# Queries of two steps projected together, with keys first: an attention and ConvFFN layer

## The edit

The queries of steps 2b and 2b+1 are projected together in block b. The main matmul takes 64 tokens as its stationary side and 256 weight columns as its moving side (128 before), and its two column halves of the array now hold the two steps (before, the two heads). The halo matmuls run over all eight parts of the input width for each of four (step, head) pairs; before, each head had two partial sums that a turning matrix added. Queries are copied, turned and rotated once per block instead of once per step. The first step's keys come first. Blocks 1 to 5 stand before the second head's keys of every even step, and the turn stands in the middle of a key projection. The chunk order is k0, q0, q1, k1, k2, q2, q3, k3 and so on. Chunks 4 to 7 get four more buffers: those of `raw_c`, which share their memory with `wh` and one `wl`, free until the first key split. `qpad` has three buffers and not two.

```diff
+BLOCKS = STEPS // 2
+def chunk_order():
+    order = []
+    for i in range(STEPS):
+        order += [("k", i)] + ([("q", i), ("q", i + 1)] if i % 2 == 0 else [])
+    return order
+QK = chunk_order()
+QK_CHUNKS = len(QK)
+CHUNK_OF = {what: n for n, what in enumerate(QK)}
 V0 = QK_CHUNKS
-XT_AT, MISC_AT = 6, 14
+XT_AT, MISC_AT = 7, 14
...
+SPLIT = [CHUNK_OF["k", i] for i, (_, g) in enumerate(STEP) if g] + list(range(V0, OUT0))
...
+EARLY = {4: RAWS + 1, 5: RAWS, 6: RAWS + 3, 7: RAWS + 2}
 def raw_slot(n):
+    if n in EARLY:
+        return EARLY[n]
     return n % RAW_A if n < QK_CHUNKS else SLOT[n]
...
+                elif before is not None and raw_slot(n) >= RAWS and before < QK_CHUNKS:
+                    sp.wait_ge(v_done, UNITS)
                 elif before in SPLIT_AT:
                     sp.wait_ge(low_ready, 2 * SPLIT_AT[before] + 2)
                 elif before is not None:
-                    i, keys = before // 2, before % 2
-                    sp.wait_ge(k_ready if keys else q_ready, 2 * i + 2 if keys else i + 1)
-                elif raw_slot(n) >= RAWS:
-                    sp.wait_ge(v_done, UNITS)
+                    what, i = QK[before]
+                    sp.wait_ge(k_ready if what == "k" else q_ready, 2 * i + 2 if what == "k" else i // 2 + 1)
+                elif n in EARLY:
+                    pass
...
-                load_chunk(XT_AT + half)
-            load_chunk(XT_AT + 2)
-            load_chunk(XT_AT + 3)
+            load_chunk(XT_AT)
+            load_chunk(XT_AT + 1)
             sp.dma_start(keytab[:, :, :], key_tab).then_inc(key_tab_loaded, 16)
-            for n in range(XT_AT + 4, MISC_AT):
+            for n in range(XT_AT + 2, MISC_AT):
                 load_chunk(n)
...
-            def project_q(i):
-                n = 2 * i
-                if i >= 1:
-                    pe.wait_ge(q_copied, i)
-                    loaded(n)
-                w = cols(raw(n))
+            def project_q(b):
+                if b >= 1:
+                    pe.wait_ge(q_copied, b)
+                w = [cols(raw(CHUNK_OF["q", 2 * b + x])) for x in range(2)]
                 for k in range(KT):
-                    if i == 0 and k % 4 == 0:
-                        pe.wait_ge(xw_loaded if k else xw_half, 16)
-                        pe.wait_ge(raw_in[0] if k else first_half, 16)
-                    for hh in range(2):
-                        mm(bank[hh * OWN:(hh + 1) * OWN, Q_BANK, 0:E], xw[:, k, 0:OWN], w[:, k, hh * E:(hh + 1) * E],
+                    for x in range(2):
+                        if k == 0:
+                            loaded(CHUNK_OF["q", 2 * b + x])
+                        mm(bank[x * OWN:(x + 1) * OWN, Q_BANK, 0:CW], xw[:, k, 0:OWN], w[x][:, k, :],
                            start=k == 0, stop=k == KT - 1, skip_group_check=True)
-                for a in range(KT // 2):
+                for k in range(KT):
                     for q in range(4):
-                        k, hh = (q % 2) * (KT // 2) + a, q // 2
-                        last = mm(bank[32 * q:32 * q + 32, Q_BANK, E:2 * E], xw[:, k, OWN:OWN + 32], w[:, k, hh * E:(hh + 1) * E],
-                                  start=a == 0, stop=a == KT // 2 - 1, skip_group_check=True)
+                        x, hh = q // 2, q % 2
+                        last = mm(bank[32 * q:32 * q + 32, Q_BANK, CW:CW + E], xw[:, k, OWN:OWN + 32], w[x][:, k, hh * E:(hh + 1) * E],
+                                  start=k == 0, stop=k == KT - 1, skip_group_check=True)
                 last.then_inc(q_ready, 1)
-            def project_k(i, hh):
-                n, t = 2 * i + 1, 2 * i + hh
+            def project_k(i, hh, turned=None):
+                n, t = CHUNK_OF["k", i], 2 * i + hh
                 _, g = STEP[i]
                 if t >= 2:
                     pe.wait_ge(k_terms, t - 1)
                 cs = slice(hh * E, (hh + 1) * E)
                 if g == 0:
-                    if hh == 0:
+                    if t >= 1:
                         loaded(n)
                     w = cols(raw(n))
                     for k in range(KT):
-                        last = mm(bank[:, K_BANK + hh, 0:WIN], w[:, k, cs], xw[:, k, :], start=k == 0, stop=k == KT - 1)
+                        if t == 0 and k % 4 == 0:
+                            pe.wait_ge(xw_loaded if k else xw_half, 16)
+                            pe.wait_ge(raw_in[0] if k else first_half, 16)
+                        if k == KT // 2 and turned is not None:
+                            turn_q(turned)
+                        last = mm(bank[:, K_BANK + hh, 0:WIN], w[:, k, cs], xw[:, k, :], start=k == 0, stop=k == KT - 1,
+                                  skip_group_check=True)
                     last.then_inc(k_ready, 1)
                     return
                 def ready(quarter):
-                    if quarter % 2 == 0:
+                    if hh == 0 and quarter % 2 == 0:
                         chunk_half(n)(quarter // 2)
-                    if i == FIRST_KEYS:
+                    if i == FIRST_KEYS and hh == 0:
                         pe.wait_ge(xt_low, quarter + 1)
+                    if quarter == 2 and turned is not None:
+                        turn_q(turned)
                 h3, l3 = (cols(t) for t in split(n))
                 three(bank[:, K_BANK + hh, 0:S],
                       [((h3[:, k, cs], l3[:, k, cs]), (xth[:, k, :], xtl[:, k, :])) for k in range(KT)],
-                      ready if hh == 0 else None, 4).then_inc(k_ready, 1)
-            def turn_q(i):
-                pe.wait_ge(q_copied, i + 1)
-                if i == 0:
+                      ready, 4).then_inc(k_ready, 1)
...
+            def turn_q(b):
+                pe.wait_ge(q_copied, b + 1)
+                if b == 0:
                     pe.wait_ge(ident_loaded, 16)
                     pe.wait_ge(tab_loaded, 16)
                 else:
 
-                    pe.wait_ge(q_terms, i)
-                qt = bank[:, QT_BANK, 0:2 * ROWS].rearrange("p (h n) -> p h n", h=2)
-                nc.tensor.transpose(qt[:, :, 0:OWN], qrow[:, i % 2, 0:E], ident[:, :])
-                mm(qt[:, :, OWN:], qrow[:, i % 2, E:], coretab[:, T_TURN:].rearrange("p (h n) -> p h n", h=2),
+                    pe.wait_ge(q_terms, b)
+                qt = bank[:, QT_BANK, 0:4 * ROWS].rearrange("p (x h n) -> p x h n", x=2, h=2)
+                for hh in range(2):
+                    nc.tensor.transpose(qt[:, :, hh, 0:OWN], qrow[:, hh * E:(hh + 1) * E], ident[:, :])
+                mm(bank[:, QT_BANK, 0:4 * ROWS].rearrange("p (q n) -> p q n", q=4)[:, :, OWN:], qrow[:, CW:],
+                   coretab[:, T_TURN:].rearrange("p (q n) -> p q n", q=4),
                    start=True, stop=True, skip_group_check=True).then_inc(q_turned, 1)
...
-                    q = qpad[:, i % 2, hh, :, :]
+                    q = qpad[:, i % 3, hh, :, :]
...
-            for i in range(STEPS):
-                project_q(i)
-                project_k(i, 0)
-                turn_q(i)
-                if i >= 1:
-                    scores(i - 1)
+            project_k(0, 0)
+            project_k(0, 1)
+            project_q(0)
+            for i in range(1, STEPS):
+                project_k(i, 0, 0 if i == 1 else None)
+                scores(i - 1)
                 if i in MERGE_AT:
                     turn_probs(MERGE_AT[i])
-                project_k(i, 1)
+                if i % 2 == 0:
+                    project_q(i // 2)
+                project_k(i, 1, i // 2 if i % 2 == 0 else None)
...
-                    if a >= SPLITS:
+                    if a < SPLITS:
+                        if a == 0:
+                            sc.wait_ge(q_ready, 2)
+                        else:
+                            sc.wait_ge(k_ready, 2 * a + 4)
+                    else:
...
-            for i in range(STEPS):
+            copy_q(0)
+            for i in range(1, STEPS):
                 if i in MERGE_AT:
                     merge_weights(MERGE_AT[i])
                     scale_probs(MERGE_AT[i])
-                copy_q(i)
-                if i == FIRST_KEYS - 2:
-                    high_inputs(0)
                 if i == FIRST_KEYS - 1:
                     high_inputs(1)
                 if i + 1 >= FIRST_KEYS and i + 1 < STEPS:
-                    high(2 * i + 3)
+                    high(CHUNK_OF["k", i + 1])
                 if i == STEPS - 1:
                     high(V0)
                     high(V0 + 1)
-                if i >= 1:
-                    exps(i - 1)
+                exps(i - 1)
                 if i in MERGE_AT:
                     store_p12(MERGE_AT[i])
+                if i % 2 == 0:
+                    copy_q(i // 2)
+                if i == FIRST_KEYS - 2:
+                    high_inputs(0)
...
-                    rope_k(i - 1, 1)
+            rope_k(0, 0)
+            rope_k(0, 1)
+            rope_q(0)
+            for i in range(1, STEPS):
                 if i in MERGE_AT:
```

(88 more changed lines are left out.)

## What the kernel has to compute

```python
DILATION_PAIRS = ((128, 1), (512, 4), (2048, 16))
qkv = (h @ w_in).reshape(B_, S_, N_GROUPS, 3, HEADS_PER_GROUP, HEAD_DIM)   # 3 groups, 8 heads of 128
q = rotary(qkv[:, :, :, 0], cos, sin) * (HEAD_DIM ** -0.5)
k = rotary(qkv[:, :, :, 1], cos, sin)
v = qkv[:, :, :, 2]
for g, (window, dilation) in enumerate(DILATION_PAIRS):
    o, lse = dilated_window_group(q[:, :, g], k[:, :, g], v[:, :, g], window, dilation)
    outs.append(o)
    lses.append(lse)
w = jax.nn.softmax(jnp.stack(lses, axis=0), axis=0)
o = jnp.sum(w[..., None] * jnp.stack(outs, axis=0), axis=0)
y = o.reshape(B_, S_, ATTN_OUT_WIDTH) @ w_out
x = layer_norm(DEEPNORM_ALPHA * x + y, ln_g[i, 0], ln_b[i, 0])
gate, val = jnp.split(x @ w_up, 2, axis=-1)                                # d_ff = 2816
f = (jax.nn.silu(causal_depthwise_conv(gate)) * val) @ w_down
x = layer_norm(DEEPNORM_ALPHA * x + f, ln_g[i, 1], ln_b[i, 1])
```

## The kernel as it stood

| | |
|---|---|
| median of 3 runs | 346.9 us (346.27 to 347.59) |
| the profiled execution | 346.96 us; span of its slowest core 345.1 us (all cores 343.3 to 345.1) |
| granted TensorE clock, by core | 0.994 to 0.996 |
| busy | TensorE 323.1 us (94%), VectorE 183.1 (53%), ScalarE 100.9 (29%), GpSimd 33.3 (10%) |
| the DMA queues | 85.87 MB, mean 249 GB/s |
| 0 to 10 us of the span | TensorE busy 1.04 us, DMA 151 GB/s |
| 10 to 20 us | TensorE busy 8.83 us, DMA 351 GB/s |
| key matmuls of group 0 (L484), 128 of them | 24.1 us busy |

### Its profile

How to read it: one execution, slowest core, us unless ns; L and a number is a source line. 1 busy time by engine, 2 the same in 40 slices (tenths; PEclk the granted TensorE clock), 3 DMA queues, 4 the chain that set the end, 5 groups by cost and what they waited for, 6 DMA issues and landing times.

```text
span 345.1 us, 7648 instructions; the slowest of 8 cores (343.3 to 345.1 us)
## 1 busy us (share of the span) xinstructions
PE 323.1 (94%) x3326; PEld 262.6 (76%) x3326; DVE 183.1 (53%) x370; ACT 100.9 (29%) x196; POOL 33.3 (10%) x44
## 2 busy tenths in 40 slices
PE   0899998999999999999999999999899999999991
PEld 0699997878888888888877898999766766666660
DVE  0034466728395475919887567889336231122134
ACT  1001344121123213121536467777301311111110
POOL 1011110213122121213020000000001000000001
PEclk9999999999999999999999999999999999999998
DMA  6999999992715245160649999999388999999951
GB/s 121 358 303 323 320 330 299 307 324 112 245 42 204 80 165 175 72 239 7 245 133 292 311 341 338 338 331 353 126 280 300 291 315 338 342 338 339 342 200 30
DMA packets 13096, 85.87 MB, mean 249 GB/s; under 512 B 1604, under 2 KB 2116, under 8 KB 3464
## 3 DMA queue, kind: packets, MB, share of 16 engines
q1 hardware_dynamic: 12904, 85.26, 74.2%
q10 hardware_dynamic: 160, 0.13, 0.1%
HBM read 85.12 MB, written 0.26 MB: 247 GB/s over the span
## 4 chain that ended last, share of the span: by engine, by line
PE 68%; issue 23%; DVE 3%; DMA 3%; ACT 1%; POOL 0%; SPq 0%; POOLq 0%; DVEq 0%; ACTq 0%
PE bank L435 9%; PE bank L437 8%; PE bank L436 8%; PE bank L484 7%; PE bank L463 7%; PE bank L594 4%; PE bank L468 4%; PE bank L601 4%; PE bank L603 3%; PE bank L602 3%; DMA raw_a<-in_w_qk 3%; PE bank L670 2%; PE bank L578 2%; PE bank L579 2%; PE bank L529 1%
## 5 line engine op out<-in xcount | busy, mean ns | idle before, releaser
L435 PE MATMUL bank<-xth,wh 128*128 128x512 f32 x128 | 51.6, 403 | 1.3 <-issue 1.3
L437 PE MATMUL bank<-xth,wl 128*128 128x512 f32 x128 | 49.9, 390 | 0.0
L436 PE MATMUL bank<-xtl,wh 128*128 128x512 f32 x128 | 49.9, 390 | 0.0
L601 PE MATMUL bank<-wh,yh 128*68 128x128 f32 x192 | 40.4, 243 | 2.3 <-DVE yl L1062 2.2
L1194 POOL TENSOR_TENSOR krot<-krot 128x512 f32<-128x512 f32 (+1 forms) x23 | 24.1, 1049 | 142.6 <-DVE krot L983 142.6
L603 PE MATMUL bank<-wh,yl 128*68 128x128 f32 x192 | 37.0, 225 | 0.0
L602 PE MATMUL bank<-wl,yh 128*68 128x128 f32 x192 | 37.0, 225 | 0.0
L463 PE MATMUL bank<-raw_a,xw 128*64 128x128 f32 x384 | 25.6, 288 | 10.1 <-DMA raw_a<-in_w_qk 10.1
L463 PEld LDWEIGHTS bank<-raw_a,xw 128*64 128x64 f32 x384 | 22.2, 144 | 13.9 <-issue 13.9
L1138 DVE TENSOR_SCALAR cv<-bank,convp 128x64 f32<-128x64 f32 x22 | 6.6, 340 | 48.3 <-PE bank L741 48.3
L1062 DVE TENSOR_TENSOR yl<-bank,yh 128x272 fp32r<-128x272 f32 (+1 forms) x32 | 25.3, 800 | 12.4 <-ACT yh L870 12.3
(11 more groups left out here) (127 smaller groups left out, 518.4 us busy)
## 6 DMA issues: line engine op xcount, KB each, us to landing
raw_a<-in_w_qk SPq DMA_DIRECT2D x23, 1024.0 KB, 8.7
raw_b<-in_w_up SPq DMA_DIRECT2D x13, 1024.0 KB, 21.8
raw_b<-in_w_v SPq DMA_DIRECT2D x8, 1024.0 KB, 13.5
raw_b<-in_w_down SPq DMA_DIRECT2D x5, 1024.0 KB, 24.7
raw_c<-in_w_up SPq DMA_DIRECT2D x5, 1024.0 KB, 31.3
raw_a<-in_w_v SPq DMA_DIRECT2D x4, 1024.0 KB, 7.4
raw_a<-in_w_up SPq DMA_DIRECT2D x4, 1024.0 KB, 17.6
raw_a<-in_w_out SPq DMA_DIRECT2D x3, 1024.0 KB, 26.0
```

Source lines behind the costliest of these rows:

```text
L435: mm(o, sh, mh, start=i == 0, stop=False)
L436: mm(o, sh, ml, start=False, stop=False)
L437: last = mm(o, sl, mh, start=False, stop=i == n - 1)
L601: mm(o, a, h, start=first, stop=False, skip_group_check=True)
```

## Forecast, written ahead of the run

The prediction took TensorE to bound the kernel. It set 4.8 us gained over six query blocks against 4.3 us lost, with later stages shifting along, and predicted 346.2 us, range 342.5 to 350.

## On the chip

New time over old: 1.0252, so slower.

The changed kernel takes 355.69 us (354.78 to 356.47, four runs), against 346.9 us before: 8.8 us slower, ratio 1.0252 with a 95% interval of 1.0215 to 1.0289. All times here are medians of executions in which no die of the chip was disturbed; in a few others the cores of one or both dies ran at a lower granted clock, and they are left out. The span of the profiled execution grew from 345.1 to 354.2 us on the slowest core.

What follows compares the result with a forecast made beforehand.

Steps and rivals of the forecast that it cites:

- The gain of the wide blocks: At the six query blocks: cheaper main instructions, one turn and one change of shape fewer, saving 0.8 us each, 4.8 us.
- The wait for the second query chunk: At the first block, which needs three chunks: keys end about 16 us, the chunk lands near 18 us, losing 2 us.
- The wait before the first split keys: No query projection covers VectorE's low parts there any more: a wait of about 3 us for 1.3, so 1.5 more.
- The first scores: The first scores wait for freshly turned queries, losing another 0.5 us.
- The end of the last step: After step 11 TensorE has 3 us less cover for VectorE, losing perhaps 0.3 us.
- what it newly waits for counts in full: Across the kernel, with TensorE the bound, time spared and new waits of TensorE both count in full.
- The strongest case for slower: Query blocks gain only 0.3 us each and the two early waits are 3 and 2.5 us: about 350.5 us.
- the smaller losses: The forecast's 0.5 us at the first scores and perhaps 0.3 us after step 11.

## Looking back

### Why the prediction was wrong

The forecast was 346.2 us, no change, as a gain of 4.8 us against losses of 4.3 us (which give 346.4 us). The kernel took 355.7 us. The main cause: TensorE now stands still at three places for 2.0 to 3.3 us, and on the slowest core its granted clock falls at each from 2.4 to 1.2 GHz and stays low for some 3 to 6 us of the work behind. Of the 6.9 us of new waits 4.3 were foreseen; the clock was not in the sum. With the waits filled with matmuls whose result nobody reads, the clock stayed at 0.994 to 0.996 and the kernel took 350.15 us: 5.5 us of the 8.8 us came back with the clock.

Step by step, with the slowest core's traces:

- **The gain of the wide blocks: 0.8 us each forecast, 0.76 measured for each of the four later ones.** That is a stretch of two steps at full clock, 30.17 us in place of 30.93. Of it 0.33 us are the queries (two steps' queries took 5.82 us and a block takes 5.49) and 0.29 the turns (two took 0.65 us and one takes 0.36). The main instructions of 256 columns took 3.61 us a block and not 3.4. The second block, among the plain float32 keys, saves about 0.5 us (two steps there took 18.82 us and now take 18.33, one wait of 0.31 us left out), and the first is taken as the same, so six give 4.0 us, not 4.8. The mechanism held. With the dips removed, by seven matmuls in the first wait and by splitting the inputs and the first value chunk a step earlier, the kernel took 346.6 us, level with the one before, while 2.6 us of extra waits and filling were still in it.
- **The wait for the second query chunk: 2 us more forecast, 2.0 measured** (3.2 us in place of 1.2), and another 0.4 us at the fourth block that was not forecast. That the size came out was luck: the forecast had TensorE wait 1.1 us among the first keys and take 6 us, and the chunk land near 18 us, but there was no such wait, the keys took 7.4 us, and the block went on at 20.3 us. What was missed is that the 30 main instructions behind it then took 6.57 us instead of 3.67: 2.9 us more. On the eight cores of that execution they took 3.67 us twice (waits of 1.80 and 2.85 us), 5.00 to 5.35 us four times (2.32 to 2.87) and 6.57 us twice (3.15 and 3.30).
- **The wait before the first split keys: about 3 us in place of 1.3 forecast (a difference of 1.7 us, counted as 1.5), 3.3 measured.** VectorE was still at the low parts of the inputs and of these weights, as forecast. The keys behind it took 8.23 us where they take 5.55 at the full clock: 2.7 us more. With the inputs split one step earlier, which shortened this wait by 2.3 us, the kernel took 350.38 us: 5.3 us less, more than twice what the wait itself gave back.
- **The first scores: 0.5 us forecast, 0.6 measured,** and 0.3 us at the third scores that was not forecast.
- **The end of the last step: 0.3 us forecast, 1.6 measured** (2.0 in place of 0.5). Without its own query projection the step gives VectorE 3 us less, and the two value chunks that it splits there hold up the last rotation; with the first of them split a step earlier the wait was 0.2 us. The stretch from the last scores to the next turn of probabilities took 7.17 us instead of 5.77, as the clock had halved again: 1.4 us.

Together, on the slowest core: 6.9 us of waits (2.4, 2.0, 0.9 and 1.6 at the four places) and 7.0 us of clock (2.9, 2.7 and 1.4), less 4.0 us saved. Two more terms belong to the balance. The kernel before lost 4.0 us to slow work at its start, which took up to twice as long as the same work a step later, and the changed kernel, which begins with keys, lost 2.1 us there: 1.9 us less. And a stop costs more than the listed idle time, as the two main instructions of a block that run ahead of it show 0.65 us where two in the full stream take 0.23, and the rest of the block starts anew: some 0.6 us at the first block and as much at the fourth. The sum is 9.2 us, where the span of the slowest core grew by 9.1.

The failed step is thus "what it newly waits for counts in full", taken as one for one: on the slowest core three waits brought 7.0 us of half clock on top of their length. A smaller miss is the size of the waits, 6.9 us and not 4.3. The strongest case for slower that the forecast named, 350.5 us, had the waits larger and the gain smaller (its terms give 350.6, or 351.4 us with the smaller losses); it too left the clock at 2.4 GHz.

The four buffers for early chunks had no part in it that can be seen: without them the kernel took 355.8 us, against 355.7 with them.

### What to carry to other kernels

Where TensorE is the bound and all eight cores count, price a new wait of 2 to 3 us at up to twice its length: some core is likely to lose the clock behind it, and the kernel takes the time of the slowest. Look at the granted clock in windows of 2 us right behind the wait, and on every core, as the cores of one execution differ. To tell a wait from the clock behind it, fill the wait with matmuls that nobody reads. When work is merged into larger blocks, ask which other engine used the smaller pieces as cover (here the queries of each step hid the splits on VectorE), and move that engine's work earlier in the same change. A projection that needs two weight chunks at once should not be the second thing that a kernel does while its weights still arrive.

### What the runs showed that I had not expected

Adding 20 useless matmuls made the kernel 5.5 us faster. The same wait cost cores differently: in one execution, 2.85 us left the clock alone on core 1, 2.32 us did not on core 5, and 3.15 us halved it for longest on core 4; behind waits of 2.04 to 2.06 us seven cores lost 1.4 to 1.6 us and core 0 nothing. What decides it, other than the length of the wait, no run here shows. The cores' mean clocks spread from 0.971 to 0.986 where they had lain within 0.002. In the run with the second step's keys moved ahead, waits of 0.57 and 1.28 us, 0.9 us of work apart, also ended in half clock on five cores, while three others with the same two waits kept 1.00.
